# Self-attention query chunks ahead of cross-attention heads, norm chunks and squares on GpSimd, and a re-ordered start, in an eight-core transformer layer

### What is the reference?

```python
h = rms_norm(x, norm_mix_g)
proj = h @ w_in                      # u | q | k | v
q = rope(rms_norm(q, q_norm_g)); k = rope(rms_norm(k, k_norm_g))
attn = moba_attention(q, k, v)       # own block of 256 causal, and the top 3 earlier blocks
pool = pool_mixer(u, pool_w, pool_scale)          # windows 2, 4, 8, 16
x = x + concat([pool, attn]) @ w_out
h = rms_norm(x, norm_xattn_g); m = rms_norm(mem, norm_mem_g)
q = rms_norm(h @ w_xq, xq_norm_g); k, v = m @ w_xkv; k = rms_norm(k, xk_norm_g)
x = x + softmax(q k^T / 16) v @ w_xo
h = rms_norm(x, norm_ffn_g)
up = causal_conv3(h @ w_up) + conv_b
x = x + (silu(gate) * val) @ w_down
```

### What was edited?

There are six edits. (1) Start: the residual tiles are loaded first and the first norm of tile 0 reads them; the memory's norm, keys and values are interleaved with the q, k, v projections of tile 0, with the order of the weights changed alike; GpSimd's start loads are split over two semaphores. (2) For tiles 1 to 7 GpSimd takes the squares of the next tile's input and adds them over the eight chunks, one after each second "gated" product, and TensorE sums once over the partitions at the end of the stretch. (3) In together(), the values matmuls of a head's first unit (head 1 and up) come one unit later, and two more pieces of room stand there. (4) The output projection no longer waits until VectorE has emptied the last feed-forward bank. (5) In the middle, the projection of q chunk hd + 4 comes ahead of the query projection of cross head hd, and the cross head's squares one place later; VectorE and ScalarE follow. (6) Chunks 6 and 7 of the norms in front of cross-attention and of the feed-forward are done by GpSimd in two instructions each.

```diff
+HOLD = 2
...
-    at = [first_up if m < lead else first_up + (m - lead + 1) * (last - first_up) // (len(units) - lead + 1)
-          for m in range(len(units))]
+    begins = [m for m, (_, h, kt) in enumerate(units) if kt == 0 and h]
+    room = [0] * lead + [1 + (m - 2 in begins) * HOLD for m in range(lead, len(units))]
+    at = [first_up + sum(room[:m + 1]) * (last - first_up) // (sum(room) + 1) for m in range(len(units))]
     order, later, sums, m, done = [], [], [], 0, -1
+    every = 4 if i < 0 else 0
 
     def unit(m):
+
+        if m >= 3 and m - 3 in begins:
+            values(m - 3)
         order.append(("scores", m))
-        if m >= 2:
+        if m >= 2 and m - 2 not in begins:
             values(m - 2)
...
-        if done >= 0 and not later and squares:
+        if every and squares and n % every == every - 1:
             order.append(("square", squares.pop(0)))
...
             if kind == "val":
                 order.append(("gated", g))
+                if g % 2 and squares:
+                    order.append(("square", squares.pop(0)))
...
+    if a + 1 < NT:
+        order.append(("squares", 0))
...
-    for j in range(8):
-        weight(("xkv", j), w_xkv[j], *((pe_mk, 2 * j + 2) if j < 4 else (pe_mv, 2 * (j - 4) + 2)))
     for i in range(-1, NT):
         a = i + 1
         if i >= 0:
             for j in range(4):
                 weight(("out", i, j), w_out[j], pe_wo, 8 * i + 2 * j + 2)
         for n in range(8):
+            if a < NT:
+                weight(("qk", a, n), w_qk[n], pe_qk, 8 * a + n + 1)
             if i >= 0 and n >= 4:
                 weight(("xq", i, n - 4), w_xq[n - 4], pe_xq, 8 * i + 2 * (n - 4) + 2)
-            if a < NT:
-                weight(("qk", a, n), w_qk[n], pe_qk, 8 * a + n + 1)
+            if i < 0 and n >= 4:
+                weight(("xkv", n - 4), w_xkv[n - 4], pe_mk, 2 * (n - 4) + 2)
         if a < NT:
             for j in range(2):
                 weight(("v", a, j), w_v[j], pe_v, 8 * a + 4 * j + 4)
+        if i < 0:
+            for j in range(4):
+                weight(("xkv", 4 + j), w_xkv[4 + j], pe_mv, 2 * j + 2)
         if i >= 0:
             for j in range(4):
                 weight(("xo", i, j), w_xo[j], pe_xw, 8 * i + 2 * j + 2)
...
-        for n in range(12):
-            stage(0, n)
+        for oc in range(8):
+            residual(0, oc)
+        sp.dma_start(out=MTF, in_=memT).then_inc(ld_mem, 16)
...
+        def norm(i, which):
+            pool.wait_ge(a_rn, 4 * i + 2 * which + 2)
+            for c in (6, 7):
+                if c == 7:
+                    pool.wait_ge(g_ht, 4 * i + 2 * which + 1)
+                own(pool.tensor_tensor(ACC[:], XT[:, c, :], R_N[:], op=ALU.mult))
+                own_wait()
+                pool.tensor_scalar(HT[:, c, :], ACC[:], vcol((V_GFFN if which else V_GX) + c), None,
+                                   op0=ALU.mult).then_inc(g_ht, 1)
+
...
                 if ahead:
                     refill("qk", a, n)
-                    if n == 2:
-                        rope_add(a, 0)
+                if main and n == 0:
+                    norm(i, 0)
+                if ahead and n == 2:
+                    rope_add(a, 0)
             if ahead:
                 rope_add(a, 1)
             for n in range(4, 8):
+                if ahead:
+                    refill("qk", a, n)
+                    rope_add(a, n - 2)
                 if main:
                     refill("xq", i, n - 4)
-                if ahead:
-                    rope_add(a, n - 2)
-                    refill("qk", a, n)
+                else:
+                    refill("xkv", n - 4)
             if ahead:
                 rope_add(a, 6)
                 refill("v", a, 0)
                 rope_add(a, 7)
                 refill("v", a, 1)
+            if not main:
+                for j in range(4):
+                    refill("xkv", 4 + j)
             if main:
                 for j in range(4):
                     refill("xo", i, j)
+                norm(i, 1)
...
+        def square(a, c):
+
+            pool.wait_ge(ld_xs[c % 4], 16 * ((16 * (a - 1) + c) // 4 + 1))
+            x = XS[:, c % 4, :]
+            if c == 0:
+                pool.tensor_tensor(ACC[:], x, x, op=ALU.mult).then_inc(g_sq, 1)
+                return
+            own(pool.tensor_tensor(x, x, x, op=ALU.mult))
+            own_wait()
+            pool.wait_ge(g_sq, 8 * (a - 1) + c)
+            if c < 7:
+                pool.tensor_tensor(ACC[:], ACC[:], x, op=ALU.add).then_inc(g_sq, 1)
+                return
+            if a >= 2:
+                pool.wait_ge(pe_sx, 8 * (a - 1))
+            else:
+                pool.wait_ge(pe_s1, 8)
+            pool.tensor_tensor(SQX[:, 0, :], ACC[:], x, op=ALU.add).then_inc(g_sq, 1)
...
+        def normed(i, which, k):
+
+            if k < 6:
+                pe.wait_ge(v_ht, 12 * i + 6 * which + k + 1)
+            else:
+                pe.wait_ge(g_ht, 4 * i + 2 * which + k - 5)
...
             if oc == 0:
                 pe.wait_ge(v_mix, 4 * (i + 1))
-                pe.wait_ge(v_empty, ENTRY0[i])
                 pe.wait_ge(a_pt, UNIT0[i + 1])
...
+            if not main:
+                memory_squares()
...
             for hd in range(4):
+                if ahead:
+                    qk_project(a, hd + 4)
+                    qk_rotate(a, hd + 2)
+                if main and hd:
+                    xq_squares(i, hd - 1, ahead)
+                elif hd:
+                    memory_key_squares(hd - 1)
                 if main:
                     xq_project(i, hd)
+                else:
+                    memory_keys(hd)
                 if ahead:
-                    qk_rotate(a, hd + 2)
                     qk_squares(a, hd + 3, main)
-                    qk_project(a, hd + 4)
-                if main:
-                    xq_squares(i, hd, ahead)
-            if main:
-                cross_scores(i, 0)
             if ahead:
                 qk_rotate(a, 6)
                 wt = weights("v", a, 0)
                 values(a, 0, wt)
+            if main:
+                xq_squares(i, 3, ahead)
+                cross_scores(i, 0)
+            else:
+                memory_key_squares(3)
+            if ahead:
                 values(a, 1, wt)
...
-                elif what == "square":
-                    if m == 0:
-                        pe.wait_ge(v_end, 8 * (a + 1))
-                        pe.wait_ge(a_end, 8 * (a + 1))
-                    first_norm(a + 1, m)
+                elif what == "squares":
+                    pe.wait_ge(v_end, 8 * (a + 1))
+                    pe.wait_ge(a_end, 8 * (a + 1))
+                    pe.wait_ge(g_sq, 8 * (a + 1))
+                    pe.matmul(PSB[B_O], ONES, SQX[:, 0, :], start=True, stop=True).then_inc(pe_s1, 1)
...
-                norm(i, 0, (4, 5, 6, 7))
+                norm(i, 0, (4, 5))
...
+                t1(a, hd + 4)
                 if main:
                     xqd(i, hd)
-                t1(a, hd + 4)
+                else:
+                    memory_keys(hd)
                 t2(a, hd + 3)
                 fin(a, hd + 3)
                 if hd == 0:
...
-                norm(i, 1, range(8))
+                norm(i, 1, range(6))
```

More of the change, by code:

```diff
@@ L378, in sp_program @@
                 rope(a)
-                for n in range(12, 16):
-                    stage(a, n)
+                if a:
+                    for n in range(12, 16):
+                        stage(a, n)
                 for n in range(4):
@@ L418, in pool_program @@
     def pool_program(pool):
[L419 to L422, removed]
+        pool.dma_start(out=CB[:], in_=cst_d).then_inc(ld_cb, 16)
         own_n = [0]
@@ L504, in sums @@
                     own(ins)
+        def square(a, c):
[15 more added lines that the diff above has]
+            pool.tensor_tensor(SQX[:, 0, :], ACC[:], x, op=ALU.add).then_inc(g_sq, 1)
         for n in range(SLOTS):
             load(n)
-        for j in range(8):
-            refill("xkv", j)
+        for n in range(2):
+            store(n)
+        pool.dma_start(out=PW[:], in_=pool_w).then_inc(ld_pool, 16)
+        for s in range(2):
+            pool.dma_start(out=KR[64:80, s, :], in_=oneh_d).then_inc(ld_pool, 16)
         for i in range(-1, NT):
@@ L528, in pool_program @@
                     sums(i, *m)
+                elif what == "square":
+                    square(a + 1, m)
     def pe_program(pe):
-        pe.wait_ge(ld_pool, 16 * 4)
+        pe.wait_ge(ld_cb, 16)
         def weights(*key):
@@ L543, in project, with memory_squares @@
             return mm
-        def memory():
+        def memory_squares():
             for c in range(KC):
                 pe.wait_ge(a_sm, c + 1)
[L548 to L560, removed]
-            pe.wait_ge(v_mk, 8)
[L562 to L572, removed]
@@ L574, in first_norm, with memory_keys @@
-        def first_norm(a, c):
-            pe.wait_ge(a_s1, 8 * a + c + 1)
```

(77 more changed lines are left out.)

70 lines of the change are left out of this document (36 added, 34 removed).

### What does the profiler show before the change?

One profiled execution on the slowest core, in us unless ns is written; L12 is line 12 of the kernel. 1 busy time (PEld: TensorE's weight loads), 2 busy tenths in 40 slices (PEclk: granted clock), 3 DMA queues, 4 the chain that ended last, 5 costly groups with the idle time before them and its releaser, 6 DMA issues.

```text
span 2673.1 us, 39954 instructions; the slowest of 8 cores (2645.0 to 2673.1 us)
## 1 busy us (share of the span) xinstructions
PE 2292.3 (86%) x10864; PEld 1029.8 (39%) x10864; DVE 1459.8 (55%) x2655; ACT 1482.6 (55%) x2554; POOL 731.3 (27%) x976
## 2 busy tenths in 40 slices
PE   3558888788888888989898899988999898999799
PEld 2223333243334433443343444434444343444233
DVE  3355676356746477365654466445564454552384
ACT  2335553256635566366764577645876357783452
POOL 1323353223322143122322133221332122321032
PEclk9779999899999999999999999999999999999899
DMA  8758789842256232752336423364233732225234
GB/s 165 148 134 182 158 181 200 239 124 93 97 167 198 72 103 80 229 138 79 102 110 203 126 80 97 107 209 123 78 98 96 205 112 80 87 71 182 79 115 137
DMA packets 120931, 353.01 MB, mean 132 GB/s; under 512 B 15984, under 2 KB 21872, under 8 KB 120176
## 3 DMA queue, kind: packets, MB, share of 16 engines
q0 software_dynamic: 70496, 254.87, 35.3%
q1 hardware_dynamic: 50224, 95.59, 12.2%
HBM read 334.18 MB, written 48.76 MB: 143 GB/s over the span
## 4 chain that ended last, share of the span: by engine, by line
PE 60%; DVE 12%; issue 9%; DMA 7%; ACT 6%; POOL 4%; DVEq 0%; SPq 0%; ACTq 0%; POOLq 0%
PE dd L541 24%; PE dd L880 8%; PE dd L842 7%; PE dd L822 6%; PE dd L662 4%; DMA kept_d<-WR 3%; PE dd L714 3%; DMA XS<-xT 2%; DVE SCR L1346 2%; POOL SCR L526 2%; DVE SCR L1402 1%; DVE HT L1182 1%; PE dd L827 1%; PE dd L617 1%; DVE SCR L1349 1%
## 5 line engine op out<-in xcount | busy, mean ns | idle before, releaser
L541 PE MATMUL dd<-HT,WR 128*128 128x512 bf16 (+1 forms) x3648 | 914.1, 388 | 60.5 <-DVE SCR L1351 24.3
L441 POOL DMA_DIRECT2D WR<-kept_d x448 | 249.9, 558 | 1206.9 <-PE dd L541 539.0
L541 PEld LDWEIGHTS dd<-HT,WR 128*128 128x128 bf16 x3648 | 355.2, 99 | 502.2 <-issue 131.9
L1094 ACT ACTIVATE PT<-dd 128x1024 bf16<-128x1024 f32 (+4 forms) x472 | 385.4, 825 | 180.3 <-PE dd L829 73.1
L1346 DVE SCALAR_TENSOR_TENSOR SCR<-dd,VEC,SCR 128x511 f32<-128x511 f32 x352 | 263.1, 747 | 292.6 <-ACT ZZ L1113 290.5
L1112 ACT ACTIVATE SCR<-dd,VEC 128x512 f32<-128x512 f32 x352 | 273.0, 776 | 176.3 <-PE dd L541 173.6
L880 PE MATMUL dd<-SCR,WR 128*128 128x512 bf16 x1408 | 345.6, 391 | 24.4 <-DMA WR<-w_dn 19.3
L526 POOL TENSOR_TENSOR SCR<-SCR 128x512 f32<-128x512 f32 x176 | 225.0, 1278 | 340.9 <-DVE SCR L1351 303.0
L822 PE MATMUL dd<-QTA,KR 80*128 80x512 bf16 x896 | 274.3, 389 | 14.9 <-ACT PT L1094 13.3
L1349 DVE SCALAR_TENSOR_TENSOR SCR<-dd,VEC,SCR 128x510 f32<-128x510 f32 x352 | 263.3, 748 | 37.4 <-DVE SCR L1346 0.9
L842 PE MATMUL dd<-PT,VA 128*128 128x512 bf16 x628 | 195.3, 393 | 59.8 <-DVE SCR L1397 55.6
(11 more groups left out here) (127 smaller groups left out, 2725.3 us busy)
## 6 DMA issues: line engine op xcount, KB each, us to landing
WR<-kept_d POOLq DMA_DIRECT2D x252, 512.0 KB, 3.9
WR<-kept_d POOLq DMA_DIRECT2D x112, 352.0 KB, 4.1
XS<-xT SPq DMA_DIRECT2D x128, 256.0 KB, 7.5
WR<-kept_d POOLq DMA_DIRECT2D x84, 256.0 KB, 3.6
kept_d<-WR POOLq DMA_DIRECT2D x36, 512.0 KB, 8.8
XT<-xT SPq DMA_DIRECT2D x64, 256.0 KB, 5.9
yT<-OST SPq DMA_DIRECT2D x64, 256.0 KB, 5.8
WR<-w_up POOLq DMA_DIRECT2D x22, 512.0 KB, 8.4
```

The source lines that it names most:

```text
L441: pool.dma_start(out=w_slot(n), in_=loads[n][0]).then_inc(ld_w[n % SLOTS], 16)
L541: mm = pe.matmul(PSB[bank][:, 0:cols], wt[:, k, cc * 128:(cc + 1) * 128], src[:, k, 0:cols], start=(k == 0), stop=(k == KC - 1))
L1094: act.activation(PT3[m % 3][:, q0:end], DD[m % 2][:, q0:end], AF.Exp, scale=0.125).then_inc(a_pt, 1)
```

### How fast was the old version?

| | |
|---|---|
| time, median of 3 runs | 2672.07 us |
| the profiled execution's own time | 2674.3 us |
| its span (slowest core) | 2673.1 us |
| spans of the 8 cores | 2645.0 to 2673.1 us |
| mean granted TensorE clock of the cores | 0.952 to 0.959 |
| TensorE matmul busy | 2292.3 us (86%) |
| VectorE busy | 1459.8 us (55%) |
| ScalarE busy | 1482.6 us (55%) |
| GpSimd busy | 731.3 us (27%) |
| one norm chunk on VectorE (L1182), mean | 785 ns |

### What was predicted before the run?

The prediction took TensorE as the bound, busy 2292.3 of 2673.1 us. Gains of 40 + 40 + 7 + 15 + 25 = 127 us, less 17, gave 2672 - 110 = 2562 us, range 2522 to 2610.

### What happened to the run time?

Change in run time: +0.41%.

The changed kernel takes 2690.45 us in the median of 20 runs, the one before 2674.6 us in runs beside it. The ratio is 1.0041, with an interval of 1.0025 to 1.0057: it is slower by 0.4%, where 4% less time was forecast. So the change costs 12 to 13 us of mean span.

A forecast was written before the change was run, and what follows sets the result against it.

The forecast's parts named there:

- head hold: Start of a head: values matmul waits 65.8 us for VectorE's copy; one unit's delay and more filler hide about 40 us.
- squares: Ones-matmul of the squares: 34.7 us of waits for ScalarE and 49 matmuls (11 us) go; about 40 us together.
- output projection: At the output projection, the dropped wait gives perhaps 7 us.
- norm chunks and new order: Waits for HT (23.9) and at the values projection (23.8) meet new order and two GpSimd chunks; only 15 us counted.
- start: First 132 us, holding 58 us of TensorE work: interleaving load, memory projections and first norm saves about 25 us.
- 17 given back: Taken off the summed gains for waits that move to the next releaser (VectorE, ScalarE, weights): 17 us.
- GpSimd has room: GpSimd, busy for only 27% of the span, has room for the squares, about 20 us a tile.

### Why was the prediction wrong?

The prediction was 2562 us, 4% faster; the kernel became 0.4% slower, a ratio of 1.0041. The direction was wrong, and 2690 us lies far outside 2522 to 2610.

The main cause of the outcome: two of the eight chunks of both norms on GpSimd cost about 45 us, more than the 33 us that all the rest of the change gained. With those chunks back on VectorE and all else kept, the kernel took 0.9881 of the time before (interval 0.9767 to 0.9994) instead of 1.0041, and with the squares taken from GpSimd too, 0.9839 (0.9791 to 0.9888); with only the squares taken from it, and the norm chunks kept there, it was 1.0026 (0.9995 to 1.0058). The mean span of the cores went from 2672.4 us to 2626.2 with the norm chunks back, and from 2665.1 (squares off GpSimd) to 2620.9 with the norm chunks back too: 46 and 44 us. Without its norm chunks on GpSimd the change is worth 33 us of the 2660 before, and 40 without the squares there too.

The prediction's sum was 40 (head hold) + 40 (squares) + 7 (output projection) + 15 (norm chunks and new order) + 25 (start), less 17 given back. As an estimate from the runs told below, what came was 28 (start, with the squares' loss there not counted) + 11 (hold) - 7 (squares) - 45 (norm chunks), together 13 us of loss, and 12 to 13 were measured.

**The step that failed first and cost most: the waits for the norm and at the values projection "meet the new order and two chunks on GpSimd", "so I count only 15 us" of gain.** Measured, the two chunks alone lose 44 to 46 us. The prediction saw two of the facts that matter: a GpSimd pass takes 1.25 us and a chunk two of them, and the norm stands ahead of the rope addition in GpSimd's queue. It then booked them as a smaller gain. Followed through, they are a loss. GpSimd's two chunks last 6.9 us, from 1783.3 to 1790.2 us in the middle of tile 5; the rope addition behind them started 3.9 us after its operand was there, and VectorE stopped for it for 3.0 us; VectorE's next rope multiplication, which frees the bank of the fifth q, k projection, came late; and TensorE stood there for 5.0 to 5.3 us in each of seven middles, 2.2 us in most of them with the chunks back on VectorE. The waits for that bank rose from 1.0 to 54.3 us in all, 24.6 with the chunks back. Behind each of these seven gaps the granted clock was 0.50 (1.2 GHz), so that eight matmuls took 3.57 us instead of 1.89, 12 us together. From the first q, k projection to the end of the values projection a middle went from 57 us to 61 or 62 in tiles 1 to 6, and was 56 to 58 with the chunks back on VectorE. With the chunks kept on GpSimd but those of the first norm moved behind the first two rope additions (a ratio of 0.9959, 0.9938 to 0.9980), 20 to 22 us came back. In the trace before, the price could be read: VectorE waited for GpSimd's rope addition 59 times already, 113.5 us in all, so nothing could stand in front of one for nothing. Its rows there (L455 is the addition; us in total, times, longest):

```profile
DVE QTA L1220 <- POOL SCR L455: 66.4, 32, 4.9
...
DVE SCR L1216 <- POOL SCR L455: 47.1, 27, 4.8
```

**What it missed altogether: GpSimd slows VectorE.** While GpSimd's norm instructions ran, two norm chunks took VectorE 2.95 us instead of 1.42; the mean of all went from 785 to 1194 ns. VectorE gave away 32 chunks and was busy for 37 us more, 1496.6 us instead of 1459.8. The norm chunks are not all of that: with them back on VectorE it was 1475.5 us, with only the squares taken from GpSimd 1475.5 as well, and with both 1457.7. GpSimd's squares slow VectorE too, above all the small addition that releases the feed-forward banks: 167 ns in the mean before, 212 in the changed kernel, 169 with the squares off GpSimd. VectorE's rope multiplication between the two pairs of norm chunks, which reads PSUM and one tile of SBUF, kept its 0.74 us. The Trainium skill, page "SBUF — State Buffer", section "Who interferes with whom", says that a VectorE instruction with two SBUF inputs contends with a GpSimd instruction that reads SBUF, since its second input comes through the read interface that the two engines share, and that one with at most one SBUF input, outside the modes that take two ports, does not. The trace agrees on both: the norm chunk, with x and the root both in SBUF, doubles, and the rope multiplication does not move.

**The squares, booked at 40 us, gave nothing.** Of the 34.7 us of waits for ScalarE's squares 7.7 were for tile 0, whose squares stay on ScalarE; the other 27.0 and 49 matmuls did go. With the squares put back on ScalarE the ratio was 1.0026 against 1.0041, no difference, and the mean span 2665.1 us against 2672.4: by that, GpSimd's squares cost 7 us, and 5 us where the norm chunks were back as well. By stages they won 9 us in the stretches, lost 5 in the middles and 9 at the start, where TensorE waits 11.0 us for the last of them. Part of what they won went to another wait: in the stretch a square stands in GpSimd's queue ahead of a pooling sum, VectorE waits for the sum (5.08 us in one case), and feed-forward banks are released later: 74.7 us of waits for them, 58.3 without the squares. "GpSimd has room" was read from its busy share, 27%; what counted was who waits for the next item in its queue, and what its instructions do to VectorE's.

**The head hold, booked at 40 us, gave 11 to 16.** It puts the values matmuls of a head's first unit one unit later, with more filler before them, and hides what it should: the wait at the heads fell from 65.8 to 3.5 us, and came back to 71.5 when it was undone. But undoing it took 31 us from the waits for feed-forward banks and 24 from those for exp, and the ratio was only 1.0100 against 1.0041, an interval of 1.0015 to 1.0186 that doesn't clear the 16 us of zero; the mean span of the cores, 2683.4 us against 2672.4, says 11. The likely reason, which no run shows by itself, is that VectorE and ScalarE set the rate of that stretch: more feed-forward pieces in a row run into the banks that VectorE still has to release. The prediction gave 17 us back for such waits in all; the heads alone needed three times that.

**The start, booked at 25 us, was near.** It gave 19 us (174.1 us to the first middle instead of 193.1), and 28 with the squares off GpSimd (165.5).

**The output projection's dropped wait, booked at 7 us, shows no gain.** No run puts that wait back alone. In tiles 2 to 6 the projection follows the matmul before it without the 1.2 us gap that stood there, but then takes 17.2 to 21.5 us in tiles 1 to 6, where it took 15.1 to 18.0, since VectorE's first norm between the additions waits for its input's reload: such waits rose from 12.3 to 31.4 us. That a later root of the first norm was behind it was a first reading, and it fell: with that root made early the ratio stayed at 1.0039, and VectorE waited 6.3 us for the reload instead. Nor is it GpSimd's work: with norm chunks and squares both off GpSimd the projection still took 15.1 to 20.5 us. The reloads are issued later behind the start of the projection (4.1 to 4.4 us instead of 1.6 to 2.3 in tiles 2 to 6) and the first of them lands 8.1 to 9.9 us after its issue instead of 5.4 to 8.5; why they take longer was not settled.

**Still open:** how the half of the norm chunks' cost that their place in the queue does not explain divides into VectorE's slower chunks and its remaining waits for GpSimd, and how much time the lower mean clock (0.945 against 0.953) takes by itself, beyond the 12 us behind the seven gaps. At one place it can be read: of the 4.1 us that VectorE loses in the middle of tile 5 up to the end of its wait for the rope addition, 1.5 are its own slower chunks ahead of the operand, and the rest is the addition's place behind GpSimd's norm. Nor was the new order of the q, k chunks, without the rest, run alone.

### What carries over to other kernels?

An engine with 27% busy time has room only where nobody waits for the next item in its queue: before work is given to it, look on the timeline at what stands behind the new work, who waits for that, and how long that one waits already. A wait that an order hides can be paid again at the next releaser (here some 55 of 68 us came out at other waits), so book such a gain net of the waits for the same engine's other products. Work taken from VectorE saved nothing here, since the helper's instructions slowed VectorE's own.

### What did the hardware show that was not expected?

- Two norm chunks on VectorE, with two inputs from SBUF each, took 1.42 us alone and 2.50 to 2.95 us while GpSimd's TENSOR_TENSOR (1.26 us) or TENSOR_SCALAR (1.80 us) ran on SBUF; VectorE instructions with one input from PSUM and one from SBUF stayed at 0.67 to 0.74 us. GpSimd's TENSOR_TENSOR took 1.26 to 1.31 us in 30 of its 32 norm passes (1.54 and 1.83 us in the other two), and most of them take 1.25 to 1.28 us elsewhere; the delay fell mostly on VectorE.
- An addition on VectorE over 128x2, both inputs in SBUF, took 151 ns with no GpSimd instruction beside it and 650 ns in the mean, up to 2.3 us, in the 43 of 352 cases that ran beside one. It releases the feed-forward banks, so the smallest instruction on the path was hit hardest.
- GpSimd's TENSOR_SCALAR, with one input, from 128x512 f32 to bf16, took 1.80 us, longer than its TENSOR_TENSOR with two inputs in f32, 1.26 us. The Trainium skill, page "GPSIMD Engine Reference", section "4.1 Engine selection", calls GpSimd about two times slower than VectorE for two inputs and near line rate for one. The two-input pass agrees here (1.26 us, against 1.42 us for two of VectorE's); the one-input pass of this form does not: all 32 took 1.80 to 1.81 us, and here the measurement decides.
- Each of the seven gaps of 5.0 to 5.3 us on TensorE in the middles was followed by a granted clock of 0.50 (1.2 GHz) for the next 3.8 us, and eight matmuls took 3.57 us. With the norm chunks back on VectorE the gap there was 2.2 us in six middles, and behind four of them the clock stayed at 1.0 (2.4 GHz) and the eight took 1.89 us; behind the other two it was 0.57 and 0.67 in the mean of the next 3.8 us.
